# Weight slabs split in two halves, with the order of some splits and sums changed

**Profile.** How to read it: one execution, slowest core, us unless ns; L and a number is a source line. 1 busy time by engine, 2 the same in 40 slices (tenths; PEclk the granted TensorE clock), 3 DMA queues, 4 the chain that set the end, 5 groups by cost and what they waited for, 6 DMA issues and landing times.

```text
span 3307.0 us, 39617 instructions
## 1 busy us (share of the span) xinstructions
PE 3104.0 (94%) x15550; PEld 2251.1 (68%) x15550; DVE 1545.3 (47%) x2123; ACT 1140.4 (34%) x1899; POOL 364.3 (11%) x274
## 2 busy tenths in 40 slices
PE   6989999979998979999999999998999999989998
PEld 3867777854433338775778688886776677868876
DVE  5677344350111144545344666634554333576643
ACT  3245332231111124446333333313445433243322
POOL 2456020010000001111110010000211110010000
PEclk8988999989999999999999999999999999999999
DMA  6011443458999972210122223233211122323322
GB/s 225 26 51 52 162 143 115 154 202 353 421 421 422 421 262 66 63 53 32 58 74 92 77 90 102 83 97 90 66 52 40 45 71 77 102 64 102 98 84 73
DMA packets 241689, 436.85 MB, mean 132 GB/s; under 512 B 9696, under 2 KB 180192, under 8 KB 216160
## 3 DMA queue, kind: packets, MB, share of 16 engines
q1 hardware_dynamic: 241504, 434.32, 36.6%
HBM read 432.19 MB, written 2.10 MB: 131 GB/s over the span
## 4 chain that ended last, share of the span: by engine, by line
PE 55%; DVE 5%; ACT 2%; DVEq 1%; issue 1%; DMA 0%; ACTq 0%; SPq 0%
PE bank L2350 39%; PE bank L2472 6%; PE bank L2411 2%; PE bank L2428 2%; PE bank L2447 1%; PE bank L2387 1%; PE bank L1950 1%; DVE ring_r L2756 1%; PE bank L2417 1%; PE bank L2442 1%; ACT ring_r L2579 1%; DVE layers_norm_rstd L1982 1%; DVE layers_work_r L2756 0%; DMA ring<-in_w_in 0%; DVE layers_negmax L2790 0%
## 5 line engine op out<-in xcount | busy, mean ns | idle before, releaser
L2756 DVE TENSOR_TENSOR ring_r<-ring,ring_r 128x2048 fp32r<-128x2048 f32 (+2 forms) x162 | 327.1, 2019 | 407.9 <-ACT ring_r L2579 405.7
L2350 PE MATMUL bank<-experts_x_hi_r,ring_r 128*128 128x512 f32 x1320 | 445.6, 403 | 7.0 <-DVE ring_r L2756 7.0
L2350 PE MATMUL bank<-x_r,ring_r 128*128 128x512 f32 x1056 | 419.2, 397 | 0.0
L2579 ACT ACTIVATE ring_r<-ring 128x2048 fp32r<-128x2048 f32 (+2 forms) x162 | 272.2, 1680 | 370.6 <-PE bank L2350 258.5
L2350 PE MATMUL bank<-layers_work_r,ring_r 128*128 128x512 f32 x1312 | 388.4, 397 | 0.0
L2350 PEld LDWEIGHTS bank<-experts_x_hi_r,ring_r 128*128 128x128 f32 x1320 | 249.2, 189 | 91.5 <-issue 26.5
L2350 PE MATMUL bank<-ring_r 128*128 128x512 f32 (+1 forms) x984 | 306.1, 373 | 0.0
L2350 PEld LDWEIGHTS bank<-layers_work_r,ring_r 128*128 128x128 f32 x1312 | 246.9, 188 | 67.9 <-issue 7.9
L3022 POOL TENSOR_TENSOR layers_p<-layers_p,layers_recip 128x512 f32<-128x512 f32 (+2 forms) x160 | 145.1, 923 | 1328.7 <-DVEq L2800 1328.7
L2350 PEld LDWEIGHTS bank<-x_r,ring_r 128*128 128x128 f32 x1056 | 199.3, 189 | 47.8 <-issue 1.4
L2350 PEld LDWEIGHTS bank<-ring_r 128*128 128x128 f32 x984 | 179.1, 189 | 35.9
(11 more groups left out here) (472 smaller groups left out, 5788.6 us busy)
## 6 DMA issues: line engine op xcount, KB each, us to landing
ring<-in_w_in SPq DMA_DIRECT2D x74, 1024.0 KB, 5.3
ring<-in_w_ffn_in SPq DMA_DIRECT2D x44, 1024.0 KB, 5.0
mixer_kept<-in_w_up SPq DMA_DIRECT2D x33, 1024.0 KB, 26.0
mixer_kept<-in_w_down SPq DMA_DIRECT2D x28, 1024.0 KB, 26.7
mixer_kept<-in_w_gate SPq DMA_DIRECT2D x27, 1024.0 KB, 26.6
ring<-in_w_gate SPq DMA_DIRECT2D x24, 1024.0 KB, 26.6
ring<-in_w_down SPq DMA_DIRECT2D x23, 1024.0 KB, 25.2
ring<-in_w_ffn_out SPq DMA_DIRECT2D x32, 704.0 KB, 4.5
```

Of the source, the lines that this page charges most:

```text
L2350: last = pe.matmul(out, lhs, rhs, start=start and k == 0, stop=stop and k == len(pairs) - 1)
L2579: act.activation(r32(whole(key, hi_at(i, key))), whole(key, raw_at(i, key)), ACT.Identity).then_inc(slab_round, 1)
L2756: dve.tensor_tensor(r32(tile), tile, r32(hi), ALU.subtract).then_inc(done, 1)
```

**Starting point.**

| quantity | before |
| --- | --- |
| median of 3 runs | 3308.01 us (3302.43 to 3310.38) |
| span of the profiled execution | 3307.0 us |
| PE (TensorE matmul) busy | 3104.0 us, 94% |
| DVE (VectorE) busy | 1545.3 us, 47% |
| ACT (ScalarE) busy | 1140.4 us, 34% |
| POOL (GpSimd) busy | 364.3 us, 11% |
| slab splits: ScalarE, line 2579, x162 | 272.2 us, mean 1680 ns |
| slab splits: VectorE, line 2756, x162 | 327.1 us, mean 2019 ns |
| chain that ended last: PE line 2350 | 39% of the span |

**Computes.**

```python
x = layer_norm(x, ln_in_g, ln_in_b)
for l in range(DEPTH_2):                       # 2
    proj = jnp.einsum('bsd,de->bse', x, w_in[l])
    ...                                        # neighbourhood, differential and latent attention
    merged = (gates[:, :, 0] * jnp.einsum('bse,ed->bsd', na_out, w_branch[l, 0])
              + gates[:, :, 1] * jnp.einsum('bse,ed->bsd', df_out, w_branch[l, 1])
              + gates[:, :, 2] * jnp.einsum('bse,ed->bsd', mla_out, w_branch[l, 2]))
    mix = jnp.einsum('bsd,de->bse', merged, w_out[l])
    x = layer_norm(DN_ALPHA * x + mix, ln1_g[l], ln1_b[l])
    gu = jnp.einsum('bsd,df->bsf', x, w_ffn_in[l])
    hidden = jax.nn.silu(gu[..., :D_FF]) * gu[..., D_FF:]
    ffn = jnp.einsum('bsf,fd->bsd', hidden, w_ffn_out[l])
    x = layer_norm(DN_ALPHA * x + ffn, ln2_g[l], ln2_b[l])
```

**Patch.** Every split slab is rounded and subtracted as two halves of its rows (`both_parts`), with a count of its own for the first half (`first_split`, a semaphore of the counted ones that was unused here); a chain waits for the first half at its start and for the second where it comes to it (`need_rest`). The splits of the slabs `("dfq", 1)` and `("lat", 0)` move one event later. For slab 3, the sums of the weights are made ahead of VectorE's product for slab 1; two of the four token differences are split ahead of the sums' split, the other two behind the slab's; and TensorE waits for each difference where it uses it, not for all four at product 5.

```diff
-                late = {("gate", 0, 0): ("kn", 2), ("branch", 0, 0): ("gate", 0, 1)}
+                late = {("gate", 0, 0): ("kn", 2), ("branch", 0, 0): ("gate", 0, 1),
+                    ("dfq", 1): ("tok", "dfv", 1, 0), ("lat", 0): ("tok", "dfv", 1, 1)}
...
+    tiles_first = lambda key: source[key][2] // P // 2
+    def both_parts(key, at):
+        cut, end = tiles_first(key) * source[key][4], source[key][2] // P * source[key][4]
+        return flat[:, at:at + cut], flat[:, at + cut:at + end]
...
-                            slabs.filled(pe, (i, k)) if k[0] == "mla" else halves.filled(pe, (i, k))
+                            if k[0] == "mla":
+                                slabs.filled(pe, (i, k))
+                            else:
+                                first_split.wait(pe, i * len(split_keys) + split_no[k] + 1)
+                        begun[:] = [k for k in keys if k[0] != "mla"]
+                def need_rest():
+                    while begun:
+                        halves.filled(pe, (i, begun.pop()))
...
                     for k, (lhs, rhs) in enumerate(pairs):
+                        if first is not None and k == 3 * first:
+                            need_rest()
...
                             sums_split.wait(pe, n + 1)
-                            if f == SEVENS[0]:
-                                t_split.wait(pe, i * 4 + 4)
+                        if f == SEVENS[0] and m in T_OF:
+                            t_split.wait(pe, i * 4 + T_ORDER.index(T_OF[m]) + 1)
+                        if m == 2:
+                            need_rest()
...
-                    act.activation(r32(whole(key, hi_at(i, key))), whole(key, raw_at(i, key)), ACT.Identity).then_inc(slab_round, 1)
+                    for hi, raw in zip(both_parts(key, hi_at(i, key)), both_parts(key, raw_at(i, key))):
+                        act.activation(r32(hi), raw, ACT.Identity).then_inc(slab_round, 1)
...
                     if e == ("fg", SEVENS[0] - 1):
-                        for j in T_ORDER:
...
+                        round_t(T_ORDER[:2])
...
                         round_quarters(e[1] + 1)
+                    if e == ("fg", SEVENS[0] - 1):
+                        round_t(T_ORDER[2:])
...
-                    rest(whole(key, raw_at(i, key)), whole(key, hi_at(i, key)), slab_round, i * len(split_keys) + split_no[key] + 1,
-                         halves.put((i, key)))
+                    for n, (raw, hi) in enumerate(zip(both_parts(key, raw_at(i, key)), both_parts(key, hi_at(i, key)))):
+                        rest(raw, hi, slab_round, 2 * (i * len(split_keys) + split_no[key]) + n + 1,
+                             halves.put((i, key)) if n else first_split.sem)
...
                     if kind == "fg" and e[1] + 1 in SEVENS:
-                        make_sums(e[1] + 1)
                         if e[1] + 1 == SEVENS[0]:
...
+                            rest_of_t(T_ORDER[:2])
+                        else:
+                            make_sums(e[1] + 1)
                         rest_of_sums(e[1] + 1)
                         rest_of_slab(("ffn", e[1] + 1))
+                        if e[1] + 1 == SEVENS[0]:
+                            rest_of_t(T_ORDER[2:])
...
                     elif kind == "fu":
+                        if e[1] + 2 == SEVENS[0]:
+                            make_sums(e[1] + 2)
```

More of the change, by code:

```diff
@@ L2250, in layers @@
     t_lo = {j: four(b) for j, (_, b) in spots.items()}
-    T_ORDER = (1, 3, 2, 4)
+    T_ORDER, T_OF = (1, 3, 2, 4), {5: 1, 7: 3, 6: 2, 4: 4}
     x_whole = work[:, 14 * T:22 * T].rearrange("p (k n) -> p k n", k=KD)
@@ L2264, in layers @@
     with_sixth = lambda par: second[:, par, :]
+    first_split = core.counted[11]
     ST = len(SEVENS)
@@ L2330, in layer @@
             def layer(i):
-                using, to_tell = [], []
+                using, begun, to_tell = [], [], []
                 def need(*keys):
@@ L2341, in need, with chain @@
                         for k in keys:
-                            slabs.filled(pe, (i, k)) if k[0] == "mla" else halves.filled(pe, (i, k))
-                def chain(out, pairs, start=True, stop=True, parts_done=None):
+                            if k[0] == "mla":
[6 more added lines that the diff above has]
+                        halves.filled(pe, (i, begun.pop()))
+                def chain(out, pairs, start=True, stop=True, parts_done=None, first=None):
                     for k, (lhs, rhs) in enumerate(pairs):
+                        if first is not None and k == 3 * first:
+                            need_rest()
                         if parts_done is not None and k % 3 == 0:
@@ L2372, in by_feature @@
                     chain(core.ps(key)[:, :], three([hi[:, k, c0:c0 + P] for k in range(n)], [lo[:, k, c0:c0 + P] for k in range(n)],
-                                                    rhs, rhs_lo), parts_done=parts_done).then_inc(banks.put(key), 1)
+                                                    rhs, rhs_lo), parts_done=parts_done, first=tiles_first(slab)).then_inc(banks.put(key), 1)
                 def couple(keys, fresh):
@@ L2382, in couple @@
                     for k in range(KD):
+                        if k == tiles_first(slab):
+                            need_rest()
                         pe.wait_ge(norm.ready, norm.at(i, fresh, k + 1))
@@ L2496, in layer @@
                         chain(core.ps(e)[:, 0:256], three([x_hi[k][:, tok] for k in range(KD)], [xs[k][:, tok] for k in range(KD)],
-                                                          [hi[:, k, :] for k in range(KD)], [lo[:, k, :] for k in range(KD)]))\
-                            .then_inc(banks.put(e), 1)
+                                                          [hi[:, k, :] for k in range(KD)], [lo[:, k, :] for k in range(KD)]),
+                              first=tiles_first((e[1], e[3]))).then_inc(banks.put(e), 1)
                     elif kind == "swap":
@@ L2562, in layer @@
                                                                  [hidden(hh * n + k) for k in range(n)]),
-                                         start=hh == 0, stop=hh == 1,
+                                         start=hh == 0, stop=hh == 1, first=tiles_first(("fo", e[1], hh)),
                                          parts_done=(hidden_split, i * KF + hh * n) if e[1] == 0 else None)
@@ L2592, in round_quarters, with round_t @@
                     round_slab(("ffn", f))
+                def round_t(order):
+                    for j in order:
+                        t_made.wait(act, i * 4 + T_ORDER.index(j) + 1)
+                        act.activation(r32(spots[j][0]), spots[j][1], ACT.Identity).then_inc(t_round.sem, 1)
                 def gate_curve(f):
@@ L2630, in layer @@
                     if e == ("fg", SEVENS[0] - 1):
-                        for j in T_ORDER:
-                            t_made.wait(act, i * 4 + T_ORDER.index(j) + 1)
-                            act.activation(r32(spots[j][0]), spots[j][1], ACT.Identity).then_inc(t_round.sem, 1)
+                        round_t(T_ORDER[:2])
                     if kind == "fg" and e[1] - 1 in SEVENS:
@@ L2826, in make_sums, with rest_of_t @@
                     dve.drain().then_inc(sums_made.sem, 1)
+                def rest_of_t(order):
+                    for j in order:
+                        t_round.wait(dve, i * 4 + T_ORDER.index(j) + 1)
+                        t_made.wait(dve, i * 4 + {1: 3, 3: 2, 2: 4, 4: 4}[j])
+                        dve.tensor_tensor(r32(spots[j][1]), spots[j][1], r32(spots[j][0]), ALU.subtract).then_inc(t_split.sem, 1)
                 def rest_of_sums(f):
```

**Predicted.** The prediction took TensorE, busy nearly throughout the second block, to bound the kernel, so only its stops could shrink. Its terms, 8 + 7.5 + 5 - 5, gave about 15 us: 3293 us, range 3283 to 3304 us.

**Outcome.** New time over old: 0.987, so faster.

The changed kernel took 3263.77 us (median of four runs, 3260.48 to 3265.8) against 3307.2 us before: a ratio of 0.987 with a 95% interval of 0.9858 to 0.9882, some 43 us. The profiled execution has a span of 3262.7 us against 3307.0 us, 44.3 us less.

What follows compares the result with a forecast made beforehand.

Steps and rivals of the forecast that it cites:

- The stops that it listed: TensorE's waits in the second block: 10.8 us for slabs' second parts, 7.8 us at slab 3, 9.2 us for the combination.
- the waits for a slab's second part: Seven TensorE waits at product chain starts, for raw minus rounded: halves would save about 8 of 10.8 us.
- those at the first seven-product slab: Two TensorE waits at slab 3, one per layer: all 7.8 us expected to go, entered as 7.5 us.
- those for the combination of the differential scores: Four TensorE waits for VectorE: moving two splits one event later would save perhaps 5 of 9.2 us.
- a stop was priced at its length: Second block: the change can only shorten places where TensorE stands still; shorter waits, less added cost, give about 15 us.
- The 5 us set against the added instructions: Cost of 162 more instructions each on ScalarE and VectorE, nearly all off the path, and as many satisfied TensorE waits.
- the strongest way to the other side: Each added wait within a chain breaks TensorE's weight prefetch by 0.15 us: 24 us, near 3317 us; slower had chance 0.05.

**Why the prediction was wrong in size, and where.**

The forecast was 3293 us, 15 us faster, with a range down to 3283 us; the kernel took 3263.8 us, some 43 us faster. That shorter stops make the gain was right, and the sum lacked terms. By the two profiled executions, 44.3 us apart:

- **The stops that it listed came out nearly as forecast.** It took some 8 us off the waits for a slab's second part, 7.5 us off those at the first seven-product slab (its text says all 7.8 us) and 5 us off those for the combination of the differential scores, 20.5 us in all. TensorE's waits show 8.6, 6.4 and 5.5 us less, 20.5 us too. That the sums agree to the tenth is chance.
- **The step that failed: a stop was priced at its length.** In the kernel before, several of these stops were followed by a stretch at the lower granted clock, 1.2 in place of 2.4 GHz. TensorE's busy time for the same 10284 products of the second block fell by 17.8 us with the change (1984.6 to 1966.8 us), a term that the sum did not have. The cause was tested apart: with TensorE kept busy by idle products in four stops of each layer, and no wait that ended sooner, the kernel took 3295.56 against 3306.05 us, 10.5 us faster (interval of the ratio 0.9954 to 0.9978). At one stop of 1.75 us the change gained 3.46 us, 1.55 us of it by the clock. The Trainium skill, "TensorE: Matmul & The Clock Gate", section Terms, prices throttled time by the share of the clock that is withheld, which is half of it at half the clock. The records come near it: most stretches of 3.4 us at 0.5 were worth 1.4 to 1.6 us each.
- **It left out the smaller waits beside them.** TensorE also stood for the bank of the swap (the product that rotates queries and keys), for the exponentials, for the split of the hidden values and for a copied head, all work of VectorE and ScalarE, on which whole slabs stood ahead. These waits fell by 7.3 us.
- **The 5 us set against the added instructions were not there.** The splits cost ScalarE 14.9 us more (272.2 to 287.1 us) and VectorE 15.3 us more (327.1 to 342.4 us), off the path: some 0.09 us for each of the 162 further instructions, where 0.2 us were put on it. The added waits on TensorE cost nothing that can be seen; the strongest way to the other side had put 0.15 us on each, 24 us in all, for a kernel near 3317 us. The 480 products ahead of the first layer's first normalization took 112.23 us before and 112.17 us after, with a wait within the chain for each of twelve slabs.

These products in the chain of work that ended last, of the kernel before and then of the one after (start us, us, what):

```profile
1752.06 112.23 PE bank L2350 x480
```

```profile
1737.04 112.17 PE bank L2370 x480
```

So the account is 20.5 + 7.3 us of shorter stops and 17.8 us less for the same products, nearly all of it by the clock, in the second block; the unchanged first block took 1.1 us longer in this execution.

The main cause of the measured gain is the split into halves: alone it took 3277.92 against 3307.33 us, 29.4 us, because TensorE starts 2.4 us after ScalarE begins with the slab instead of 4.3 us, and because VectorE is through with the whole slab some 0.8 us sooner, so that what stands behind it comes sooner (with the halves alone the waits for the combination fell from 9.2 to 7.6 us, those for the swap's bank from 3.7 to 2.1 us). The two splits moved behind one more event gave 15.9 us alone; the new order around slab 3 gave 4.6 us alone, less than I had expected of it, since on whole slabs that slab's split still comes last. The three overlap: together they give some 6 us less than the sum of each alone. Which of the 17.8 us belongs to which part is open, since the slow stretches do not stay with a given stop from one kernel to the next: with the two splits alone, those behind the slab stops at 1709 and 2645 us were gone too, though these stops were as long as before.

**What to carry to other kernels.**

Where TensorE is nearly always busy, look at the granted clock behind each stop, and price the stop with what the clock takes after it: here, beside 27.8 us of idle time, another 17.8 us went. A weight slab that two engines prepare in turn can be handed on in halves, so that the second engine and TensorE start on the first half; the added instructions cost some 0.09 us each, off the path. When a chain waits, look also at what stands ahead on the engine that serves it: moving two long operations of each layer behind the short ones that were waited for gave 15.9 us with no work taken away.

**What the runs showed of the hardware that was not expected.**

Stops of equal length were not all followed by a slower clock. In the kernel before, two stops of 1.75 us in the second layer end at 2644.95 and at 2743.78 us; the stretches just behind them:

```profile
2646.00:2649.00 3.00, 3.00 (x9) 2.34 (x8) 1.61 (x2) 0.99 (x1) 0.00 (x0) 0.54 0.75 221
...
2745.00:2748.00 3.00, 3.00 (x14) 2.40 (x13) 2.59 (x4) 0.66 (x1) 0.00 (x0) 1.00 0.83 256
```

TensorE ran products of the same forms ahead of both. The first stretch is granted 0.54, the second 1.00. The pattern shifts between kernels: in the run with the filled stops, slow stretches also vanished behind two stops that had not been touched, and a new one came behind a third. What the clock costs behind one stop was therefore nothing or, for most, some 1.4 to 1.8 us, and no run here shows how to tell which from the stop's length.
